# Experts of a decoder layer: rows split into f16 halves and turned by transposing DMAs instead of TensorE

## What was changed

`merge` splits the rows u into a high and a low f16 half (ScalarE copies, VectorE subtracts) and writes both, side by side, to DRAM: 2048 f16 values a row. `experts` gathers such a row, and a transposing DMA, issued by ScalarE, turns its 16 tiles of 128x128 in SBUF. VectorE splits `hid` ahead of the turn (a copy and a subtraction), and a second transposing DMA turns its 8 tiles. The transposes of TensorE, the PSUM tiles `tps` and `hps`, and the reads of them by ScalarE and VectorE are gone. ScalarE issues both DMAs after the SiLU of block b: first that of the rows of block b+1, then that of the hidden rows of block b-1, on one queue.

```diff
         ut = m.sb("ut2", [P, 2, D])
+        uh = m.sb("uh2", [P, 2, 2, D], F16)
         uT = m.sb("uT", [P, KT, P])
...
         u_out = [m.sem(f"u_out{i}") for i in range(2)]
...
         s = {n: m.sem(n + "2") for n in names.split()}
...
                         sp.dma_start(dram["sum"][bass.ds(row, P), :], ht[:, p]).then_inc(h_out[p], 16)
-                        sp.wait_ge(s["u_ready"], FROM + g * 2 + p + 1)
-                        sp.dma_start(dram["u2"][bass.ds(row, P), :], ut[:, p]).then_inc(u_out[p], 16)
+                        sp.wait_ge(s["u_low"], FROM + g * 2 + p + 1)
+                        sp.dma_start(dram["u2"][bass.ds(row, P), :], uh[:, p].rearrange("p a n -> p (a n)")).then_inc(u_out[p], 16)
                 for p in range(2):
...
+                def high(t, p):
+                    act.wait_ge(s["u_ready"], FROM + t + 1)
+                    act.wait_ge(u_out[p % 2], FROM + (t - p) * 8 + (p // 2) * 16)
+                    nc.scalar.activation(uh[:, p % 2, 0], ut[:, p % 2], ACT.Copy).then_inc(s["u_high"], 1)
+
                 def scores(t, p):
...
                 square(0, 0)
+                high(0, 0)
                 turned(0, 0)
...
                         square(t, q)
+                        high(t, 1 + p)
                         scores(t - 1, 1 - q)
...
                 square(TT - 1, 1)
+                high(TT - 1, 1)
                 scores(TT - 2, 0)
...
                         dve.wait_ge(h_out[p], FROM + g * 16)
-                        dve.wait_ge(u_out[p], FROM + g * 16)
                         nc.vector.tensor_tensor(ht[:, p], yps[p][:, :], mod2[:, 0], ALU.mult).then_inc(s["y_scaled"], 1)
...
                         nc.vector.tensor_tensor(ut[:, p], ut[:, p], mod2[:, 1], ALU.add).then_inc(s["u_ready"], 1)
+                        dve.wait_ge(s["u_high"], FROM + t + 1)
+                        nc.vector.tensor_tensor(uh[:, p, 1], ut[:, p], uh[:, p, 0], ALU.subtract).then_inc(s["u_low"], 1)
...
         idx_to = m.sb("idx_to", [P, 2], I32)
-        xg = m.sb("xg", [P, 2, D])
-        x_hi = m.sb("x_hi", [P, 2, KT, P], F16)
-        x_lo = m.sb("x_lo", [P, 2, KT, P], F16)
+        xg = m.sb("xg", [P, 2, 2 * D], F16)
+        xT = m.sb("xT", [P, 2, 2 * KT, P], F16)
         act_g = m.sb("act_g", [P, FF])
-        hid = m.sb("hid", [P, 2, FF])
-        h_hi = m.sb("h_hi", [P, FT, P], F16)
-        h_lo = m.sb("h_lo", [P, FT, P], F16)
+        hid = m.sb("hid", [P, FF])
+        hh = m.sb("hh", [P, 2, 2 * FF], F16)
+        hT = m.sb("hT", [P, 2 * FT, P], F16)
         ys = m.sb("ys", [P, 2, D])
-        tps = m.ps("tps3", [P, KT, P])
         gps, ups = m.ps("gps", [P, FF]), m.ps("ups", [P, FF])
-        hps = m.ps("hps", [P, FT, P])
         yps = m.ps("yps3", [P, D])
...
         x_in = [m.sem(f"xg_in{i}", soft=True) for i in range(2)]
+        x_turned = [m.sem(f"x_turned{i}", soft=True) for i in range(2)]
+        h_turned = m.sem("h_turned", soft=True)
         y_out = m.sem("y_out", soft=True)
...
         s = {n: m.sem(n + "3") for n in names.split()}
...
-                    since(pool, s["x_turned"], b - 1)
+                    if not isinstance(b, int) or b > 1:
+                        pool.wait_ge(x_turned[p], uses(b, p))
                     nc.gpsimd.tensor_copy(idx[:, p:p + 1], token[:, bass.ds(b, 1)]).then_inc(s["idx_ready"], 1)
...
             def _(pe):
-                def turn(b, p):
-                    pe.wait_ge(x_in[p], uses(b, p) + 16)
-                    since(pe, s["x_lo_ready"], b)
-                    for k in range(KT):
-                        mm = nc.tensor.transpose(tps[:, k], xg[:, p, k * P:(k + 1) * P], ident[:, :])
-                    mm.then_inc(s["x_turned"], 1)
-
-                def turn_hidden(b, p):
-                    pe.wait_ge(s["hid_ready"], FROM + b + 1)
-                    for k in range(FT):
-                        mm = nc.tensor.transpose(hps[:, k], hid[:, p, k * P:(k + 1) * P], ident[:, :])
-                    mm.then_inc(s["h_turned"], 1)
-
                 def product(out, x, w, kind, half, cols=slice(None)):
...
                     half = entry(pe, 2, b, 1)
-                    pe.wait_ge(s["x_lo_ready"], FROM + b + 1)
+                    pe.wait_ge(x_turned[p], uses(b, p) + 16)
                     pe.wait_ge(lo_made["gate"], FROM + e)
                     since(pe, s["silu_ready"], b)
-                    x = (x_hi[:, p], x_lo[:, p])
+                    x = (xT[:, p, 0:KT], xT[:, p, KT:2 * KT])
                     product(gps[:, :], x, (w_hi["gate"], w_lo["gate"]), "gate", half).then_inc(s["g_ready"], 1)
-                    if not is_first(b):
-                        turn_hidden(b - 1, 1 - p)
-                    turn(b + 1, 1 - p)
                     pe.wait_ge(lo_made["up"], FROM + e)
+                    since(pe, s["hid_ready"], b)
                     product(ups[:, :], x, (w_hi["up"], w_lo["up"]), "up", half).then_inc(s["up_ready"], 1)
...
                         pe.wait_ge(lo_made["down"], FROM + e + 1)
-                        pe.wait_ge(s["h_lo_ready"], FROM + b)
+                        pe.wait_ge(h_turned, b * 16)
                         since(pe, s["ys_ready"], b - 1)
...
                             cols = slice(c * CH, (c + 1) * CH)
-                            mm = product(yps[:, cols], (h_hi[:, :, :], h_lo[:, :, :]), (w_hi["down"], w_lo["down"]), "down", half, cols)
+                            mm = product(yps[:, cols], (hT[:, 0:FT], hT[:, FT:2 * FT]), (w_hi["down"], w_lo["down"]), "down", half, cols)
                         mm.then_inc(s["y_ready"], 1)
...
-                turn(0, 0)
                 blocks(pe, body)
...
-                def take_x(b, p):
-                    act.wait_ge(s["x_turned"], FROM + b + 1)
+                def turn_x(b, p):
+                    act.wait_ge(x_in[p], uses(b, p) + 16)
                     since(act, s["up_ready"], b - 1)
-                    nc.scalar.activation(x_hi[:, p], tps[:, :, :], ACT.Copy).then_inc(s["x_hi_ready"], 1)
+                    act.sem_inc(s["turn_asked"], 1)
+                    act.dma_start_transpose(xT[:, p], xg[:, p]).then_inc(x_turned[p], 16)
+
+                def turn_hidden(b, p):
+                    act.wait_ge(s["h_lo_ready"], FROM + b + 1)
+                    since(act, s["y_ready"], b)
+                    act.sem_inc(s["turn_asked"], 1)
+                    act.dma_start_transpose(hT[:, :, :], hh[:, p]).then_inc(h_turned, 16)
...
                     nc.scalar.activation(act_g[:, :], gps[:, :], ACT.Silu, scale=1.0 / WS).then_inc(s["silu_ready"], 1)
+                    turn_x(b + 1, 1 - p)
                     if not is_first(b):
-                        act.wait_ge(s["h_turned"], FROM + b)
-                        since(act, s["y_ready"], b - 1)
-                        nc.scalar.activation(h_hi[:, :, :], hps[:, :, :], ACT.Copy).then_inc(s["h_hi_ready"], 1)
-                    take_x(b + 1, 1 - p)
+                        turn_hidden(b - 1, 1 - p)
                     with act.If(begins > 0):
...
-                take_x(0, 0)
+                turn_x(0, 0)
                 blocks(act, body)
...
-                def take_x(b, p):
-                    dve.wait_ge(s["x_hi_ready"], FROM + b + 1)
-                    nc.vector.tensor_tensor(x_lo[:, p], tps[:, :, :], x_hi[:, p], ALU.subtract).then_inc(s["x_lo_ready"], 1)
-
                 def body(b, p):
...
                     rows = {n: (dve.snap(half * TILES[n]), dve.snap(TILES[n] - half * TILES[n])) for n in KINDS}
-                    if not is_first(b):
-                        dve.wait_ge(s["h_hi_ready"], FROM + b)
-                        nc.vector.tensor_tensor(h_lo[:, :, :], hps[:, :, :], h_hi[:, :, :], ALU.subtract).then_inc(s["h_lo_ready"], 1)
-                    take_x(b + 1, 1 - p)
                     with dve.If(begins > 0):
...
                     dve.wait_ge(s["silu_ready"], FROM + b + 1)
-                    since(dve, s["h_turned"], b - 1)
-                    nc.vector.scalar_tensor_tensor(out=hid[:, p], in0=ups[:, :], scalar=1.0 / WS, in1=act_g[:, :],
+                    if not isinstance(b, int) or b > 1:
+                        dve.wait_ge(h_turned, b * 16 - 16)
+                    since(dve, s["h_lo_ready"], b)
+                    nc.vector.scalar_tensor_tensor(out=hid[:, :], in0=ups[:, :], scalar=1.0 / WS, in1=act_g[:, :],
                                                    op0=ALU.mult, op1=ALU.mult).then_inc(s["hid_ready"], 1)
+                    dve.wait_ge(s["hid_ready"], FROM + b + 1)
+                    nc.vector.tensor_copy(hh[:, p, 0:FF], hid[:, :]).then_inc(s["h_hi_ready"], 1)
+                    dve.wait_ge(s["h_hi_ready"], FROM + b + 1)
+                    nc.vector.tensor_tensor(hh[:, p, FF:2 * FF], hid[:, :], hh[:, p, 0:FF], ALU.subtract).then_inc(s["h_lo_ready"], 1)
                     with dve.If(begins > 0):
...
-                take_x(0, 0)
                 blocks(dve, body)
...
```

(11 more changed lines are left out.)

## The program it belongs to

```python
D_MODEL = 1024; SEQ = 2048; N_EXPERTS = 16; TOP_K = 2; EXPERT_FF = 512; MOE_BLOCK = 128
h = h + g1 * y                                   # y: attention
u = rms_norm(h, norm_gain[i, 1]) * (1.0 + sc2) + sh2
h = h + g2 * moe_ffn(u, ...)

def run(args):                                   # one block of 128 rows, one expert
    xb, e = args
    hid = jax.nn.silu(xb @ w_gate[e]) * (xb @ w_up[e])
    return hid @ w_down[e]
```

## Where the time went without the edit

| what | value |
|---|---|
| time, median of 3 (lowest, highest) | 2267.48 us (2265.68, 2269.8) |
| profiled execution: time, span | 2265.31 us, 2263.2 us |
| TensorE busy | 2051.0 us (91%) |
| VectorE, ScalarE, GpSimd busy | 57%, 35%, 17% |
| stretch 1600 to 1800 us (experts): TensorE busy, VectorE, ScalarE, granted clock, DMA share | 200.00, 97.22, 67.38 us, 1.00, 0.62 |
| stretch 2010 to 2030 us (experts, an expert's weights are late): the same | 16.02, 13.97, 8.94 us, 0.83, 0.86 |
| in that stretch, after 3.98 us of idle TensorE: first and second eight products of gate | 3.59 and 2.92 us (1.89 at full clock) |
| stretch 1350 to 1450 us (merge): TensorE, VectorE, ScalarE | 100.00, 38.54, 19.87 us |

### Its profile

The page is one execution under the profiler, slowest core; times in us unless marked ns, Lnnn a source line. Parts: engine busy times, 40 slices in busy tenths (PEclk is TensorE's granted clock), DMA queues, the critical chain, the costliest instruction groups (busy, mean ns, idle before and its releaser), DMA issues. The chain is left out here.

```text
span 2263.2 us, 33013 instructions
## 1 busy us (share of the span) xinstructions
PE 2051.0 (91%) x10379; PEld 962.5 (43%) x10380; DVE 1296.4 (57%) x1202; ACT 802.9 (35%) x962; POOL 385.5 (17%) x335
## 2 busy tenths in 40 slices
PE   3999999989979999999997999728999999999992
PEld 1555454434433333333332455424454544445441
DVE  4874434400059999999998534383444444565750
ACT  2552322211144455545543312223232332443530
POOL 1000200000026413442252000031121211111110
PEclk8999999999989999999999999858999999999996
DMA  8322312141164144413430233237564665588755
GB/s 297 96 84 75 89 56 75 58 139 47 51 166 111 50 95 105 113 46 88 95 112 1 104 128 122 111 103 242 168 185 142 195 184 167 171 275 278 245 143 176
DMA packets 133953, 293.33 MB, mean 130 GB/s; under 512 B 10536, under 2 KB 43312, under 8 KB 133616
## 3 DMA queue, kind: packets, MB, share of 16 engines
q1 hardware_dynamic: 115008, 238.91, 32.6%
q0 software_dynamic: 12048, 43.26, 8.4%
q10 hardware_dynamic: 6816, 10.10, 1.2%
HBM read 228.54 MB, written 72.09 MB: 133 GB/s over the span
## 5 line engine op out<-in xcount | busy, mean ns | idle before, releaser
L1062 DVE TENSOR_TENSOR den<-den,prob 128x1024 f32<-128x1024 f32 (+3 forms) x288 | 364.6, 1266 | 28.8 <-ACT prob L1024 3.0
L1024 ACT ACTIVATE prob<-ring 128x1024 f32<-128x1024 f32 (+1 forms) x320 | 273.4, 895 | 238.5 <-PE ring L957 174.2
L971 PE MATMUL ops<-prob,v 128*64 128x512 f32 (+3 forms) x1280 | 271.1, 544 | 4.1 <-DMA v<-s_v 3.1
L1655 ACT ACTIVATE act_g<-gps 128x512 f32<-128x512 f32 x40 | 23.9, 598 | 421.9 <-PE gps L1604 421.9
L1573 POOL DMA_INDIRECT s_sum<-ys,idx_to x39 | 62.6, 1604 | 531.3 <-DVE ys L1710 436.8
L971 PEld LDWEIGHTS ops<-prob,v 128*64 128x64 f32 x1280 | 77.9, 136 | 135.6 <-issue 89.9
L1059 DVE COPY den<-prob 128x1024 f32<-128x1024 f32 x32 | 23.1, 721 | 180.5 <-ACT prob L1024 178.5
L912 POOL TENSOR_TENSOR ada_sum<-ada_rows,cond 128x512 f32<-128x512 f32 x8 | 11.6, 1447 | 668.2 <-DMA ada_rows<-in_ada_w_dram 388.9
L457 PE MATMUL acc<-w_hi,u_hi 128*128 128x512 f16 x512 | 124.6, 388 | 0.0
L953 PE MATMUL ring<-t_lo,t_hi 128*128 128x512 f16 (+3 forms) x320 | 113.0, 356 | 10.6 <-PEq L87 10.6
L457 PE MATMUL acc<-w_lo,u_hi 128*128 128x512 f16 x512 | 121.8, 381 | 0.0
(11 more groups left out here) (298 smaller groups left out, 3631.9 us busy)
## 6 DMA issues: line engine op xcount, KB each, us to landing
gate_stage<-in_moe_w_gate_dram SPq DMA_DIRECT2D x16, 2048.0 KB, 8.9
up_stage<-in_moe_w_up_dram SPq DMA_DIRECT2D x16, 2048.0 KB, 14.1
down_stage<-in_moe_w_down_dram SPq DMA_DIRECT2D x16, 2048.0 KB, 7.7
ada_rows<-in_ada_w_dram SPq DMA_DIRECT2D x64, 256.0 KB, 2.9
w_stage<-in_fox_w_in_dram SPq DMA_DIRECT2D x12, 1024.0 KB, 7.8
vt<-in_x_dram SPq DMA_DIRECT2D x16, 512.0 KB, 4.2
s_v<-vt ACTq DMA_DIRECT2D x32, 256.0 KB, 2.0
v<-s_v SPq DMA_DIRECT2D x8, 1024.0 KB, 12.4
```

The source lines that it names most:

```text
L971: mm = nc.tensor.matmul(ops[c % 2][rows, w0:CH], v[sl][:, j, rows], prob[i % NPROB][:, a, w0:CH], start=(j == 0), stop=(i == last_of[c]), ...
L1024: nc.scalar.activation(prob[n % NPROB][:, :, w0:CH], ring[r % NRING][:, :, w0:CH], ACT.Exp).then_inc(exp_done, 1)
L1062: nc.vector.tensor_tensor(d, d, pr, ALU.add).then_inc(den_step, 1)
```

## Expected

TensorE was taken to set the time in the experts' stage. Net waits of 66 us, merge's tail of 2 and the clock's 10 gave +78 us, 2345 us, with a range of 2218 to 2560 us.

## On the chip

Run time went up by 18.4%.

The changed kernel takes 2682.56 us (median of 4, 2674.92 to 2696.3) against 2267.62 us before: a ratio of 1.1836 (95% interval 1.1777 to 1.1896), 415 us slower.

What follows compares the result with a forecast made beforehand.

Steps and rivals of the forecast that it cites:

- What the change takes off TensorE: Experts' stage: the turns gone from TensorE are direct gain, 1.31 us a block, 52 us over some 40 blocks.
- Where the cost sits: Experts' stage: down(b-1) waits for the hidden rows' DMA, issued after SiLU(b) behind the other turn; about 4.3 us for both.
- The direction: Whole kernel: slower at a chance of 0.67, faster 0.3, same 0.03.
- one wait of about 3 us for all blocks, +66 us: Down product's wait for the hidden rows: about 3 us, net +1.7 us a block over 39 blocks, +66 us.
- The case of turns several times slower than the gather: Experts' stage: DMA turns several times slower than the gather would cost over 200 us; no chance of its own.
- ScalarE's slack: Experts' stage and merge: VectorE and ScalarE have slack, so the split adds work off the path.
- The clock: TensorE in the experts' stage: lower clock after the few longest waits, 10 us added as an estimate.
- The tail of merge: End of merge: 2 us given for the work added by the split.

## Looking back

### Why the prediction was right in its direction and wrong in its size

- **What the change takes off TensorE: right.** I took 1.31 us a block from the timeline. With only the gathered rows turned by DMA, 15 of 39 blocks took 15.97 or 15.98 us against 16.85 us, which is the 0.88 us of their transposes; with only the hidden rows turned by DMA, the one full block without a wait took 16.41 us, which is the other 0.44 us.
- **Where the cost sits: right.** I said that the hidden rows' turn, issued after the SiLU and behind the other turn, has some 4.3 us before the down product needs it. In the changed kernel TensorE waits 383.9 us for that one DMA, 36 times; before there was no such wait. That wait is the main cause of the 415 us by which the kernel got slower.
- **The direction: right, the size: far off.** Slower had a chance of 0.67. The time, 2682.56 us, lies far above the forecast of 2345 us and above the range to 2560 us.
- **The step that failed: one wait of about 3 us for all blocks, +66 us.** I took a pace between a plain copy's and the gather's and added the mean DMA share as a reason to lean to the slower. The wait is not one number. The forecast's 3 us in 39 blocks are 117 us; TensorE's idle gaps grew by 392 us. In 22 blocks the wait is 3.7 to 5.4 us, not far from 3. In 12 blocks with weights on the way it is 13 to 31 us, 270.7 us together, and these are gone when the weights' loads are cut to a tile: the kernel then takes 2432.5 us, 250 us less. I had priced a DMA by medians over other transfers of the kernel before, 2.0 to 5.5 us; next to the loads of 2 MB the same turn of 256 KB took 20.9 us, and the issue of the turn ahead of it held ScalarE's queue for 13.78 us. The case of turns several times slower than the gather, which I had named at over 200 us more, came true in these 12 blocks.
- **Why so long: three reasons, each with a run.** Form: with plain copies in place of both transposing DMAs the kernel takes 2407.3 us, 275 us less; the transposing DMA moves packets of 250 B against the 2 KB of the weights, and its issue takes 5.63 us (median), a plain copy's 0.48 us. That the packets' size is why it loses so much beside the weights is argued from these counts; no run tells the packets' size from the length of the issue. Order: with the hidden rows issued first it takes 2426.7 us, 256 us less. Weights: 250 us less, as above. The savings overlap, since order and weights together save 314 us and not 506.
- **What I had not seen: GpSimd's transfers.** The gather starts at the same moment as the turns. With only the hidden rows turned by DMA, and that turn alone on ScalarE's queue, the product still began 6.5 us after the issue in a block without weights, 0.74 us too late, and the kernel took 2434.0 us against 2265.5 us. So the 4.3 us were too short even without the other turn. With the hidden rows first and one tile of each weight loaded, 13 turns with next to nothing of other engines beside them landed after 2.8 us, and 25 beside GpSimd's transfers after 6.3 to 10.8 us. These are the gather and, in its first half, the adding of the last result rows to DRAM; no run holds one of the two back, so their shares stay open. The Trainium skill ("DMA: Bandwidth & Descriptors", Rules for kernel authors) says that DMAs of different issuing engines run on the same 16 engines and interleave; the trace agrees, with these 2.8 us and 6.3 us or more.
- **What I had not seen: the issue is work of an engine.** With the hidden rows first and one tile of each weight loaded the kernel still took 2368.7 us, 103 us more than before. TensorE waits 55.7 us for the hidden rows there. ScalarE waits 99.6 us ahead of splitting the weights, nearly all of it inside its own DMA issues, and TensorE 40.8 us for what VectorE does behind that; this link is read off the timeline. I had counted on ScalarE's slack and given the issue no time.
- **The clock: mis-sized, 10 us expected, some 84 us measured.** In the kernel before I saw a wait of 3.98 us after which eight products took 3.59 us instead of 1.89. In the changed kernel there is such a wait in nearly every block: after 4.23 us of idle time eight products take 3.59 us again, and the granted clock is 0.80 from 2000 to 2200 us, between its levels of 1.2 and 2.4 GHz. Of the 425 us by which the experts' stage grew from its first gate product to its last, gaps are 392 us, slower products 84 us, and 51 us come back from the turns.
- **The tail of merge: 2 us expected, none measured.** The first gate product of the experts' stage began 1.4 us earlier than before.

### What to carry to other kernels

Compare a transfer's landing time with its slack in the block where the other traffic is at its worst, not at the median: the same 256 KB turn landed after 3.0 us alone, 6.3 us beside GpSimd's transfers and 20.9 us beside weights' loads too, and a slack of 4.3 us covered only the first. Moving a step of 1.3 us from a full TensorE to a DMA on the critical path pays only where the slack covers the worst case; a turn with ten microseconds of slack was fully hidden in 15 of 39 blocks here, and the loss came from the other blocks. Count the issue of a DMA as busy time of the engine that issues it, above all for transposing DMAs, and count each new wait twice, once for the idle time (392 us here) and once for the slower products after it (84 us).

### What the runs showed of the hardware that I had not expected

- A transposing DMA of 512 KB in SBUF held the issuing engine's queue for 1.6 to 13.8 us in the changed kernel (median 5.63), a plain one of the same tiles for 0.48 to 0.55 us. The 13.8 us were in a block beside the loads of two weights.
- The Trainium skill ("Advanced Engine Details and Errata", X-Bar Transpose (TRN2)) says that transposing DMAs are as fast as regular ones. At their shortest the trace agrees: the hidden rows' 256 KB landed after 2.8 us as a turn and 2.9 us as a plain copy of the same tiles. At their longest they landed after 24.8 us as turns and, with plain copies in place of both turns, after 12.0 us. Beside other traffic the rule does not hold here, and the measurement decides. Landing times of the hidden rows' plain copies, shortest, median and longest:

```profile
DMA to landing us min/median/max: 2.9/6.4/12.0
```

- Landing times of both turns over the changed kernel, shortest, median and longest, first of the hidden rows, then of the gathered ones:

```profile
DMA to landing us min/median/max: 2.8/3.5/24.8
```

```profile
DMA to landing us min/median/max: 3.7/8.4/33.3
```
